# A transformer step on eight cores: layer 0 in another order, and norm squares added in fours

**Profile.** How to read it: one execution, slowest core, us unless ns; L and a number is a source line. 1 busy time by engine, 2 the same in 40 slices (tenths; PEclk the granted TensorE clock), 3 DMA queues, 4 the chain that set the end, 5 groups by cost and what they waited for, 6 DMA issues and landing times.

```text
span 2411.8 us, 38849 instructions; the slowest of 8 cores (2388.8 to 2411.8 us)
## 1 busy us (share of the span) xinstructions
PE 2277.3 (94%) x13050; PEld 1093.3 (45%) x13050; DVE 1184.8 (49%) x1944; ACT 1151.4 (48%) x1853; POOL 384.4 (16%) x687
## 2 busy tenths in 40 slices
PE   3798899999999999999999998999999999999999
PEld 1353344445444544454444543444554454444444
DVE  2435655554456532554446545574544663245443
ACT  3744653433427488552234645554252656863110
POOL 1210111211113301121012100121110331001000
PEclk9899899999999999999999999999999999999999
DMA  9676568986764545689575656678773536426444
GB/s 197 128 121 115 96 112 135 161 133 115 119 103 67 104 77 99 119 150 158 91 127 89 126 100 120 114 115 147 121 131 69 99 62 115 65 37 137 74 78 114
DMA packets 89166, 267.73 MB, mean 111 GB/s; under 512 B 18192, under 2 KB 23696, under 8 KB 88976
## 3 DMA queue, kind: packets, MB, share of 16 engines
q0 software_dynamic: 76544, 245.17, 60.8%
q1 hardware_dynamic: 12432, 20.09, 2.5%
HBM read 492.41 MB, written 11.67 MB: 209 GB/s over the span
## 4 chain that ended last, share of the span: by engine, by line
PE 84%; DMA 6%; ACT 3%; issue 3%; DVE 2%; POOL 0%; ACTq 0%; DVEq 0%; SPq 0%; POOLq 0%
PE psall L839 84%; DMA arena<-ada_w 2%; DMA arena<-rpbx 1%; DMA WC<-mlp_w 1%; DMA arena<-PA 1%; ACT RS L1434 1%; DVE arena L1894 1%; ACT arena L1525 0%; DMA nak_out<-arena 0%; PE psall L1206 0%; ACT arena L1423 0%; DMA WC<-odd_w_in 0%; DMA WC<-even_w_out 0%; DVE arena L1797 0%; ACT RS L1437 0%
## 5 line engine op out<-in xcount | busy, mean ns | idle before, releaser
L839 PE MATMUL psall<-arena 128*128 128x512 bf16 (+9 forms) x3960 | 803.2, 350 | 27.8 <-ACT arena L1525 7.0
L839 PE MATMUL psall<-hT,WC 128*128 128x512 bf16 x2608 | 621.8, 385 | 29.2 <-DVE yT L1783 6.1
L839 PEld LDWEIGHTS psall<-arena 128*128 128x128 bf16 (+2 forms) x3960 | 347.8, 98 | 442.9 <-issue 100.5
L1783 DVE SCALAR_TENSOR_TENSOR yT<-psall,mod,yT 128x512 f32<-128x512 f32 x480 | 359.1, 750 | 382.5 <-PE psall L839 379.4
L839 PE MATMUL psall<-hT,arena 128*128 128x512 bf16 x2072 | 475.7, 380 | 0.4 <-DVE arena L1797 0.3
L1797 DVE SCALAR_TENSOR_TENSOR arena<-psall,arena 128x512 bf16<-128x512 f32 x384 | 263.9, 690 | 385.4 <-ACT arena L1423 383.1
L1423 ACT ACTIVATE arena<-psall 128x512 bf16<-128x512 f32 x384 | 228.2, 596 | 426.9 <-PE psall L839 425.0
L839 PEld LDWEIGHTS psall<-hT,WC 128*128 128x128 bf16 x2608 | 250.8, 99 | 331.8 <-issue 56.6
L839 PE MATMUL psall<-arena,WC 128*128 128x512 bf16 x1408 | 339.8, 382 | 14.3 <-ACT arena L1475 5.7
L839 PEld LDWEIGHTS psall<-hT,arena 128*128 128x128 bf16 x2072 | 200.5, 98 | 232.2 <-issue 3.4
L1385 ACT ACTIVATE SQn<-yT 128x512 bf16<-128x512 f32 x192 | 119.7, 626 | 221.1 <-DVE yT L1783 165.2
(11 more groups left out here) (126 smaller groups left out, 1345.3 us busy)
## 6 DMA issues: line engine op xcount, KB each, us to landing
WC<-mlp_w POOLq DMA_DIRECT2D x128, 512.0 KB, 6.8
arena<-mlp_w POOLq DMA_DIRECT2D x128, 512.0 KB, 6.4
WC<-ada_w POOLq DMA_DIRECT2D x76, 512.0 KB, 8.2
WC<-even_w_in POOLq DMA_DIRECT2D x36, 512.0 KB, 9.8
arena<-ada_w POOLq DMA_DIRECT2D x20, 512.0 KB, 17.2
WC<-even_w_out POOLq DMA_DIRECT2D x16, 512.0 KB, 7.9
WC<-odd_w_in POOLq DMA_DIRECT2D x16, 512.0 KB, 9.3
WC<-odd_w_out POOLq DMA_DIRECT2D x16, 512.0 KB, 7.1
```

The costliest lines, as they stand in the source:

```text
L839: return pe.matmul(out, lhsT=lhsT, rhs=rhs, start=first, stop=last, skip_group_check=shared)
L1783: dve.scalar_tensor_tensor(out=yT[:, n, blk(tb)], in0=x, scalar=mod[:, l, gate + n, G.m:G.m + 1], in1=yT[:, n, blk(tb)], op0=ALU.mult, op1 ...
```

**Timings so far.**

| what | value |
|---|---|
| time, median of 3 (lowest to highest) | 2403.66 us (2402.82 to 2404.71) |
| profiled execution: its time, its span | 2413.35 us, 2411.8 us |
| TensorE busy | 2277.3 us (94%) |
| VectorE, ScalarE, GpSimd busy | 49%, 48%, 16% |
| TensorE busy in 40 to 60, 60 to 80, 80 to 100 us | 13.80, 5.54, 16.72 of 20 us |
| TensorE's granted clock there | 1.00, 0.70, 0.79 of full speed |
| DMA engines' busy share there | 1.03, 1.04, 0.67 |
| chain that ended last, 200 to 225 us | DMA of the bias tables (rpbx), 5.45 and 13.29 us |

**Reference program.**

```python
def rms_norm(x, g):
    xf = x.astype(jnp.float32)
    y = xf * lax.rsqrt(jnp.mean(xf * xf, axis=-1, keepdims=True) + EPS)
    return (y * g.astype(jnp.float32)).astype(x.dtype)
def modulate(x, g, shift, scale):
    return rms_norm(x, g) * (1 + scale) + shift
...
    for l in range(DEPTH):
        sh1p, sc1p, g1p, sh2p, sc2p, g2p = ada_mod(s_ctx, ada_w[l], ada_b[l])
        sh1s, sc1s, g1s, sh2s, sc2s, g2s = ada_mod(s_lat, ada_w[l], ada_b[l])
        hp = modulate(yp, norm1_g[l], sh1p, sc1p)
        hs = modulate(ys, norm1_g[l], sh1s, sc1s)
        if l % 2 == 0:
            ap, qp, kp, vp = even_proj(hp, even_w_in[i], even_conv_w[i], na_q_norm[i], na_k_norm[i])
            att_p = dense_attn(qp, kp, vp).reshape(Bp, Lp, NA_W)
            mix_p = jnp.concatenate([ap, att_p], axis=-1) @ even_w_out[i]
            new_na_k.append(kp)
            new_na_v.append(vp)
            a_s, qs, k_s, vs = even_proj(hs, even_w_in[i], even_conv_w[i], na_q_norm[i], na_k_norm[i])
            att_s = na_latent(qs, k_s, vs, cache_na_k[:, i], cache_na_v[:, i], na_rpb[i])
            mix_s = jnp.concatenate([a_s, att_s], axis=-1) @ even_w_out[i]
        ...
        yp = yp + g1p * mix_p
        ys = ys + g1s * mix_s
        yp = yp + g2p * sq_relu_mlp(modulate(yp, norm2_g[l], sh2p, sc2p), mlp_w1[l], mlp_w2[l])
        ys = ys + g2s * sq_relu_mlp(modulate(ys, norm2_g[l], sh2s, sc2s), mlp_w1[l], mlp_w2[l])
```

**Modification.** Four things are done. The plan of layer 0 is laid anew: queries, keys and values of P, then those of each block of S, then the convolutions, with other times and with the third load of x later and the second earlier. The squares of the first norms are taken on VectorE for P and the first block of S, on GpSimd for the second block, with buffers of their own. In all other norms ScalarE squares and VectorE adds four chunks into one before a matmul, two matmuls per block. The scheduler orders waiting steps by a mix of planned time and an urgency (the length of what follows); and in layer 0 the first two bias tables need no longer wait for the arena, since other buffers moved.

```diff
@@ -19,6 +19,8 @@
 
 
 FILL = ("m1", "m2", "mf", "ada")
+RANK = 0.3
+WAIT = dict(pe=0.1, act=0.1, dve=0.1, pool=0.1, sp=0.1)
 COST = dict(pe=0.0, act=0.63, dve=0.8, pool=1.25, sp=0.1)
 
 
@@ -145,6 +147,36 @@
         if not moved:
             break
     return due
+
+
+def urgency(book, lanes, made):
+
+    rank, order = {}, sorted(book.planned, key=lambda s: (book.planned[s], s[2]))
+    users = {}
+    for s, need in book.needs.items():
+        for x in need:
+            if book.by[x] != s:
+                users.setdefault(book.by[x], []).append(s)
+    todo = {}
+    for s in book.planned:
+        if (s[0], s[1], s[2] + 1) in book.planned:
+            users.setdefault(s, []).append((s[0], s[1], s[2] + 1))
+    left = {s: sum(1 for u in users.get(s, ()) if u in book.planned) for s in book.planned}
+    before = {}
+    for s, us in users.items():
+        for u in us:
+            if u in book.planned and s in book.planned:
+                before.setdefault(u, []).append(s)
+    free = [s for s in book.planned if left[s] == 0]
+    while free:
+        s = free.pop()
+        rank[s] = book.given.get(s, book.cost.get(s, 0.1)) + max([rank[u] + (0.2 if u[0] != s[0] else 0.0) for u in users.get(s, ()) if u in rank] + [0.0])
+        for b in before.get(s, ()):
+            left[b] -= 1
+            if left[b] == 0:
+                free.append(b)
+    top = max(rank.values())
+    return {s: top - rank.get(s, 0.0) for s in book.planned}
 
 
 def schedule(book, early, spare, after_=0.0):
@@ -171,8 +203,11 @@
         times = [(over.get(x, 0.0), spare if n[0] == "pe" and book.by[x][0] != "pe" else 0.0) for x in book.needs.get(s, ()) if book.by[x] != s]
         soonest = max(book.planned[s] - early, 0.0)
         fill = n[0] == "pe" and any(x[0] in FILL for x in made.get(s, made.get(s[:2] + (s[2] + 1,), ())))
-        heads[n[0]][n] = (max([t for t, _ in times] + [soonest]), max([t + d for t, d in times] + [soonest]), book.planned[s] + (after_ if fill else 0.0))
-
+        heads[n[0]][n] = (max([t for t, _ in times] + [soonest]), max([t + d for t, d in times] + [soonest]), prior[s] + (after_ if fill else 0.0))
+
+    prior = dict(book.planned)
+    if RANK:
+        prior = {s: (1 - RANK) * prior[s] + RANK * u for s, u in urgency(book, lanes, made).items()}
     for n in lanes:
         settle(n)
     while any(heads.values()):
@@ -180,7 +215,7 @@
         for e, hs in heads.items():
             if hs:
                 c = clock[e]
-                n = min(hs, key=lambda n: (max(hs[n][1], c + 0.1), hs[n][2], n))
+                n = min(hs, key=lambda n: (max(hs[n][1], c + WAIT[e]), hs[n][2], n))
                 t = max(hs[n][0], c)
                 if best is None or t < best[0]:
                     best = (t, e, n)
@@ -275,13 +310,13 @@
 
 MM = 1.73
 SPAN = dict(
-    q0=(47.0, 118.0), c0=(117.0, 160.0), c1=(162.0, 205.0), h0P=(124.0, 160.0), o0P=(178.0, 200.0), h0S=(164.0, 350.0),
+    q0=(42.0, 111.0), c0=(111.0, 134.0), c1=(136.0, 190.0), c2=(205.0, 230.0), h0P=(118.0, 150.0), o0P=(180.0, 202.0), h0S=(156.0, 345.0),
     mP=((212.0, 385.0), (655.0, 940.0), (1225.0, 1505.0), (1765.0, 2055.0)),
     mS=((392.0, 655.0), (945.0, 1222.0), (1495.0, 1765.0), (2045.0, 2266.0)),
     aP=(None, (408.0, 632.0), (958.0, 1190.0), (1522.0, 1740.0)),
     aS=(None, (655.0, 925.0), (1222.0, 1485.0), (1765.0, 2040.0)),
     aA=((12.0, 41.0), (280.0, 360.0), (820.0, 910.0), (1380.0, 1470.0)),
-    aB=((88.0, 120.0), (420.0, 560.0), (960.0, 1100.0), (1530.0, 1650.0)),
+    aB=((78.0, 124.0), (420.0, 560.0), (960.0, 1100.0), (1530.0, 1650.0)),
     aC=((150.0, 180.0), (580.0, 630.0), (1120.0, 1180.0), (1670.0, 1730.0)),
 )
 
@@ -344,16 +379,15 @@
     T = {}
 
     st = []
-    for G, w, k in ((GP, 0, 0), (GP, 1, 0), (GS, 0, 0), (GS, 1, 0), (GP, 2, 0), (GS, 0, 1), (GS, 1, 1), (GS, 2, 0)):
-        if w < 2:
+    for G, k in ((GP, 0), (GS, 0), (GS, 1)):
+        for w in range(2):
             st += [(("qk", G.name, 0, w, k, j), 1.95) for j in range(4)]
-        else:
-            st += [(("v", G.name, 0, vt), 1.75) for vt in range(G.nt)]
+        st += [(("v", G.name, 0, 4 * k + t), 1.75) for t in range(4)]
     lay(T, SPAN["q0"], st)
     def conv_steps(G, j):
         return [(("cx", G.name, 0, j, k, w), MM) for k in range(G.nb) for w in range(2)] + [(("cb", G.name, 0, j, k, 2), MM) for k in range(G.nb)]
 
-    for key, order in (("c0", ((GP, 0), (GP, 1), (GS, 0), (GS, 1), (GP, 2), (GP, 3))), ("c1", ((GS, 2), (GS, 3)))):
+    for key, order in (("c0", [(GP, j) for j in range(4)]), ("c1", [(GS, j) for j in range(3)]), ("c2", [(GS, 3)])):
         lay(T, SPAN[key], [x for G, j in order for x in conv_steps(G, j)])
 
     def heads_P(l):
@@ -482,7 +516,7 @@
     for t0, res, what, src, t1, freed, ncol in sorted(use, key=lambda u: u[0]):
         room = 6 if what[0] == "ada" and res == "WA" and what[2] >= 8 else len(free[res])
         s = min(range(room), key=lambda x: free[res][x])
-        due = max(t0 - (30.0 if what[:2] == ("ada", 0) else LEAD), free[res][s] + 0.3)
+        due = max(t0 - LEAD, free[res][s] + 0.3)
         loads.append((due, res, s, what, src, held[res][s], ncol))
         slot[what] = (res, s)
         free[res][s], held[res][s] = max(t1, due), freed
@@ -491,7 +525,7 @@
 
 
 ROUNDS, EARLY, SPARE, FILLER = 3, 15.0, 0.0, 5.0
-SZ, BZ, PZ, JZ = 19008, 13056, 4608, 14592
+SZ, BZ, PZ, JZ = 19008, 13056, 4608, 16960
 ARENA_W = SZ + PZ
 WA_AT = (4096, 5120, 9984, 11008, 12032, 13056, 6144, 7168)
 WB_AT = 8960
@@ -597,7 +631,7 @@
             return rings[name]
 
         banks = rings["banks"] = Banks((placed or {}).get("banks", {}), over)
-        rSQn, rSQ, rRN, rRS, rNT, rSM = ring("SQn", 2), ring("SQ", 2), ring("RN", 1), ring("RS", 2), ring("NT", 2), ring("SM", 4)
+        rSQf, rSQp, rSQn, rSQ, rRN, rRS, rNT, rSM = ring("SQf", 2), ring("SQp", 2), ring("SQn", 2), ring("SQ", 2), ring("RN", 1), ring("RS", 2), ring("NT", 2), ring("SM", 4)
 
         def view(lo, shape, dt=F32):
             w = 1
@@ -681,10 +715,10 @@
             S = n == "S"
             lo = 0 if S else SZ
             m.q, m.k, m.aT = slots(lo, 3, (128, 4, G.n), BF16)
-            lo = 6 * G.n if S else (JZ if l == 0 else BZ)
+            lo = 6 * G.n if S else (SZ + 6 * G.n if l == 0 else BZ)
             nv = G.nt + (2 if S else 0)
             values(m, view(lo, (128, nv * 4, 192), BF16))
-            lo += nv * 384
+            lo = JZ if l == 0 and not S else lo + nv * 384
             m.cg, m.ub = slots(lo, 2, (128, G.n))
             lo += 2 * G.n
             if S:
@@ -751,8 +785,12 @@
         kvt = lambda c, b: c // 2 * 4 + b * 2 + c % 2
         vt0 = lambda G, kb: 0 if G.name == "P" else (0 if kb == 0 else 2 + (kb - 1) * 4)
 
-        X0 = {0: 14.0, 1: 46.0, 2: 62.0}
-        H0 = 41.0
+        NPOOL = ("S", 0, 1, 1)
+        squares_ring = lambda N: rSQp if N == NPOOL else (rSQf if N[1:3] == (0, 1) else rSQn)
+        sq_held = [[], []]
+        n_sums = lambda N: 4 if N[1:3] == (0, 1) else 2
+        X0 = {0: 10.0, 1: 46.0, 2: 65.0}
+        H0 = 38.0
         LAG = dict(nsq=3.2, sum=2.3, shift=1.0, qks=2.9, qkr=3.6, qkn=5.0, av=2.6, ls=2.9, lr=3.6, ln=5.2, ks=1.9, kr=3.4, kt=3.0,
                    qt=6.0, qr=2.4, qn=3.4, pm=2.0, tab=5.0)
         tms = slots(0, 8, (128, 512))
@@ -768,7 +806,11 @@
                         key=lambda N: ytime(GP if N[0] == "P" else GS, *N[1:], 7)):
             SQT[N] = []
             for c in range(8):
-                sq = max(ytime(GP if N[0] == "P" else GS, *N[1:], c) + LAG["nsq"], sq + (0.7 if c % 2 else 2.9))
+                y = ytime(GP if N[0] == "P" else GS, *N[1:], c)
+                if N[1:3] == (0, 1):
+                    sq = max(y - c * 0.9 + 1.6, sq + (0.7 if c % 2 else 1.2))
+                else:
+                    sq = max(y + LAG["nsq"], sq + (0.7 if c % 2 else 1.6))
                 SQT[N].append(sq)
             R = max(sq + LAG["sum"] + 0.6, t)
             H = R + 1.8
@@ -840,15 +882,18 @@
 
             def norm_sums(G, l, which, k):
                 N = (G.name, l, which, k)
-                for c in range(4):
-                    yield SQT[N][2 * c + 1] + LAG["sum"]
+                n = n_sums(N)
+                for c in range(n):
+                    last = (c + 1) * 8 // n - 1
+                    yield SQT[N][last] + LAG["sum"]
                     if c == 0:
                         b, before = banks.take(zone(False), RTIME[N] + 1.4, ("nsum",) + N, ("rstd",) + N)
                         for w in after("pe", *before, ("ones",)):
                             pe.wait_ge(*w)
-                    for w in after("pe", ("pair",) + N + (c,)):
+                    for w in after("pe", ("pair",) + N + (c if n == 4 else last,)):
                         pe.wait_ge(*w)
-                    mm(bank(b), ones[:], SQn[:, rSQn.of(("nsq",) + N + (2 * c,)), :], c == 0, c == 3).then_inc(
+                    s = squares_ring(N).of(("nsq",) + N + (2 * c,)) if n == 4 else c
```

(56 more changed lines are left out.)

**Effect.** About level: a run takes 0.34% less time than it did.

The kernel after took 2396.22 us (median of 8), the kernel before 2404.57 us beside it: the ratio is 0.9966 with a 95% interval of 0.9953 to 0.9978, so 8.2 us less (0.0034 x 2404.57). The forecast was 2387 us, 16.7 us less: the direction held and the time lies in the range, but the gain is half of what was forecast.

A forecast was written before the change was run, and what follows sets the result against it. TensorE, busy 94% of the span, was taken as the bound; 2403.7 less 8 us (fewer norm matmuls), 8 (layer 0 waits) and 1 (bias tables) gave 2386.7, predicted as 2387 us, range 2368 to 2408.

The forecast's parts named there:

- I count 8 us of the 10: Norms outside layer 0's first: 42 matmuls fewer at 0.24 us give 10 us, of which 8 us is counted.
- The term for layer 0: Layer 0: early squares and the new plan cut TensorE's 35.1 us of waits for pairs of squares by 8 us.
- 1 us for the bias tables: Layer 0: bias tables that load earlier save 1 us.
- the 16.1 us wait: Layer 0: longest of TensorE's eight waits for pairs of squares, which sat in VectorE's queue behind key scalings awaiting stores.
- The strongest way to a slower kernel: Layer 0: value copies behind the keys hold VectorE and later squares; with half the matmul gain lost, 2415 us; slower 0.15.
- one more wait like that of 16.1 us: Layer 0: price set on value copies holding VectorE and the latent blocks' first squares behind the key stores.

**Why the prediction was right in direction and twice too large.**

**Main cause.** The whole gain came from layer 0 and the urgency, none that could be measured from the sums in fours, whose additions and order of instructions cost at least what their 42 matmuls save. The kernel before with the fours alone took 2408.48 us against 2408.99 (ratio 0.9997, 0.9988 to 1.0006); the kernel after without the fours had a ratio of 0.9944 (0.9928 to 0.9960), the whole change one of 0.9966 (0.9953 to 0.9978). The prediction counted 8 of its 17 us for the fours. The price shows on one chip: with the new layer 0, the fours and each of their norm matmuls issued twice, so that TensorE had as many as without them, the ratio was 0.9981 (0.9971 to 0.9991) instead of the 0.9944 without the fours, 8.9 us longer.

**The step that failed: "I count 8 us of the 10" for 42 norm matmuls less.** It multiplied 42 by 0.24 us for a matmul, the busy time of a group over its count, and deducted 2 us for two more additions per norm and a longer chain. Both sizes were off, and both were measured with the kernel before's order of instructions kept. With 42 of its norm matmuls cut from 512 columns to one the kernel before won 5.8 us (ratio 0.9976, 0.9965 to 0.9987), 0.14 us each instead of 0.24, though each matmul was 212 ns shorter; the one column that was left is part of the difference. With 42 more additions of 0.42 us on VectorE it lost 3.8 us (1.0016, 1.0007 to 1.0026), not 2. If the two effects add up, which no run shows, 5.8 - 3.8 = 2.0 us was to be had, and 0.7 us (by the interval between 1.4 us lost and 2.9 won) is what the fours alone gave. Nor did the prediction count that the program weaves another order of instructions around the shorter norms.

The Trainium skill (TensorE: Matmul & The Clock Gate, Back-to-back issue gap) gives 131 ns as the sustained spacing of 512-column matmuls in a stream with weight loads, and 216 ns for an isolated gap. The trace doesn't agree with the first as TensorE's own spacing: in the group of 2608 matmuls of the kernel before, each with its own weights, back-to-back matmuls start 216 ns apart at the full granted clock (median), and 212 ns lie between the durations of 512 columns and one. 42 matmuls are 9.1 us by the 216 ns. That the removal paid 0.14 us each is no spacing, but what was left of it at the end.

**Where the matmuls' time went.** It turned into waiting in other places, not at the norms, and into a lower clock behind these waits. In the kernel before TensorE was busy 2270.4 us and not busy 127.7 (medians of the cores with all records); with the fours alone 2265.0 and 131.4. On top of the new layer 0 it is plainer: 2273.0 and 111.3 without the fours, 2263.9 and 116.9 with them. By the waits, averaged over the eight cores, pairs of squares did not cost more with the fours (33.4 and 32.7 us on the old layer 0, 25.9 and 24.8 on the new), while exponentials rose from 7.9 to 12.3 us and hidden units on VectorE from 5.1 to 8.2 on the old layer 0, and waits for the weights w_k_b from 2.7 to 6.9, for mlp_w from 2.4 to 5.8 and for even_w_in from 0.1 to 2.8 on the new. The places differ from one layer 0 to the other, so no one of them is the cause; each time the program weaves a new order of instructions around the shorter norms. With each norm matmul issued twice in the order of the kernel after, the three waits for weights were as long (6.7, 6.0 and 3.7 us), so they come with the order or the additions and not with the matmuls that are gone. How much of the 8.9 us is the order and how much the additions is not settled. Nor do the traces show at which wait the 42 additions cost their 3.8 us.

What the places have in common is what follows them: after such a wait TensorE often ran for a while at the lower of its two clock levels, 1.2 instead of 2.4 GHz. In the kernel after, core 1, TensorE stands 4.01 us for a tile of mlp_w; eight matmuls then take 3.60 us instead of 1.89, and the granted clock from 985 to 995 us is 0.73. The views are this core's TensorE in order of time and that window (its length, busy us and count of PE, PEld, DVE, ACT, POOL, the granted clock, DMA share, GB/s).

```profile
979.45 1.89 PE L881 MATMUL psall<-hT,WC 128*128 128x512 bf16 x8
985.35 1.86 PE L881 MATMUL psall<-arena,WC 128*128 128x512 bf16 x4 [4.01 <-DMA WC<-mlp_w]
987.01 3.60 PE L881 MATMUL psall<-hT,WC 128*128 128x512 bf16 x8
```

```profile
985.00:995.00 10.00, 9.65 (x34) 3.86 (x35) 3.35 (x6) 1.46 (x3) 1.20 (x3) 0.73 1.00 155
```

From 400 us on a core of the new layer 0 spent 6.8 us at the lower level without the fours and 23.0 with them, on the old one 9.0 and 15.8 (means of the eight cores, one execution each). Back-to-back matmuls of 512 columns start 427 ns apart there instead of 216, so up to half of the added time, some 8 and 3 us, is lost; that is an estimate, since no run changes the clock alone.

**The term for layer 0 was near in size, in part by luck.** The prediction counted 8 us out of the 35.1 us that TensorE waited for pairs of squares, and 1 us for the bias tables, which no run prices alone. The plan of layer 0 without urgency and without fours won 6.7 us (0.9972, 0.9960 to 0.9984). The waits for pairs of squares fell by 8.6 us (33.4 to 24.8, mean of the cores), as counted, but hardly where the prediction looked. It took the 16.1 us wait for the one behind the key stores; that one is TensorE's wait from the start of the span for the first squares, and it stayed (15.5 and 15.1 us). The wait behind the key stores went only from 9.3 to 8.6 us, as feared, since VectorE in the kernel after still stands 3.44 us for nak_out at 71.5 us. What went are the short waits of 0.8 to 1.8 us from one pair of the first norms to the next, 8.6 us in sum before and 1.1 after; the squares of these norms no longer come from ScalarE.

**What was not counted: the urgency.** The prediction had no term for ordering the waiting steps by what follows them. Layer 0 with it had 0.9944, without it 0.9972, some 7 us by the ratios; the intervals meet, and the two ran on different chips. TensorE's time without work was 111.3 us with it and 117.2 without, and its time at the lower clock level in the first 400 us 27.3 and 33.7 us, against 39.3 in the kernel before. A part was given back at once: waits for even_w_out, the weights of the output projection, were 0.4 us before, 1.3 with the plan alone and 5.9 with the urgency. By the ratios 6.7 us for the plan and 6.7 for the urgency were won, and 5.3 lost again with the fours (0.9944 to 0.9966, intervals that overlap), which makes 8.1 of the 8.2 us. So the uncounted gain made up for a part of the missing one, which is luck and not the sum. That the time lay in the range tests little, since the range of 2368 to 2408 us reaches past no gain at all.

**The strongest way to a slower kernel** that the prediction named, value copies that hold VectorE on the stores, is in the trace (a value copy stands between the key scalings and the addition at 79.8 us), but the wait behind it grew no longer (9.3 and 8.6 us). Its price of one more wait like that of 16.1 us was taken from the wait at the start of the span.

**What to carry to other kernels.**

A full engine's instructions are worth their busy time only if all that feeds it keeps up: price a removal by a run in which the instructions shrink in place, with the order kept, before counting busy time as gain. Additions on an engine that is half idle are not free when another engine waits in order behind them. Where a program orders its own instructions, change one cost and the whole order moves, so the parts of a change must be run apart; here the part with the clear mechanism gave nothing, and the new layer 0 and the order gave all. Before a long wait is explained, look up at what time it stands: a total by tile puts the start of the program and a stall in its midst into one row.

**What was not expected of the hardware.**

The same kernel before took 2408.99 us on one chip and 2404.72 us on another, a difference as large as half of the change, and within one execution the eight cores' spans differed by about 20 us (2385.8 to 2406.4), so that the slowest of eight set a time 7 us above the median core. A wait of TensorE of 2 to 4 us was often followed by a stretch at the lower clock level, in which matmuls of 512 columns started 427 ns apart instead of 216. A matmul of one column still lasted 167 ns in the records against 379 ns for 512.
